# Separate job orders for the engines of an eight-core encoder block

### What is the reference?

```python
a = rmsnorm(h, g_mix[i]); z = a @ w_in[i]
q, k, v, zu, zv = jnp.split(z, splits, axis=-1)
attn_o = windowed_gqa(q, k, v, attn_sink[i])
sgu_o = chunked_sgu(zu, zv, sgu_ln_g[i], sgu_ln_b[i], sgu_w[i], sgu_b[i])
#   inside: mixed = einsum('hts,bnshc->bnthc', w_s, vv) + b_s.T[None, None, :, :, None];  gelu(zu) * mixed
merged = jnp.concatenate([rmsnorm(attn_o, g_attn_out[i]), rmsnorm(sgu_o, g_sgu_out[i])], axis=-1)
h = h + merged @ w_out[i]
c = rmsnorm(h, g_ffn[i]); gate, val = jnp.split(c @ w_up[i], 2, axis=-1)
gate = dwconv3_centred(gate, conv_w[i], conv_b[i])
h = h + (jax.nn.gelu(gate, approximate=True) * val) @ w_down[i]
pg = jax.nn.sigmoid(rmsnorm(h, g_ple[i]) @ w_ple_gate[i])
h = h + (p[i] @ w_ple_proj[i]) * pg
return rmsnorm(h, g_final)
```

### What does the change do?

Stage 1 gets one job list for each engine, in place of one for all. The rows of `hmid` are stored from ScalarE's queue; SyncE's keeps the loads of `x` and the transposes, with each load ahead of the transpose that it followed. The bias of the spatial unit leaves TensorE (a matmul of 512 columns a block) and is added by VectorE in eight instructions of 64 columns, in place of one of 512. For the embedding gate the rows are cast to bf16 unnormed, and the root of the mean square is applied as the scale of the tanh. The last block is worked in halves: it is turned by TensorE instead of a DMA transpose, and its gate, norm and store run in halves. The diff is cut to its core.

```diff
-STEADY = [("STORE_H", -4), ("KV", 0), ("SC", -1, 0), ("SC", -1, 1), ("NORM_SGU", -2), ("STATS", 1), ("MIX", -2), ("LN_B", -1), ("MASK", -1, 0),
-          ("MASK", -1, 1), ("Q", 0, 0), ("T", -2), ("Q", 0, 1), ("MIX", -1), ("LOAD_X", 4), ("MASK", -1, 2), ("SC", -1, 2), ("NORM_SGU", -1),
-          ("OUT", -3), ("MASK", 0, 0), ("SC", 0, 0), ("PV", -1), ("MASK", 0, 1), ("STORE_H", -3), ("SC", 0, 1), ("T", -1), ("NORM_ATT", -1),
-          ("MASK", 0, 2), ("SC", 0, 2), ("UVZ", 0), ("LN_A", 0), ("LN_B", 0), ("LOAD_XT", 2), ("UVZ", 1), ("RB", 1), ("PV", 0), ("OUT", -2),
-          ("LOAD_X", 5), ("NORM_ATT", 0), ("LN_A", 1)]
...
+STEADY = {
+    "PE": [("KV", 0), ("SC", -1, 0), ("SC", -1, 1), ("MIX", -2), ("Q", 0, 0), ("Q", 0, 1), ("MIX", -1), ("SC", -1, 2), ("OUT", -3), ("SC", 0, 0),
+            ("PV", -1), ("SC", 0, 1), ("SC", 0, 2), ("UVZ", 0), ("UVZ", 1), ("RB", 1), ("PV", 0), ("OUT", -2)],
+    "ACT": [("KV", 0), ("SC", -1, 0), ("STORE_H", -4), ("SC", -1, 1), ("NORM_SGU", -2), ("STATS", 1), ("SC", -1, 2), ("NORM_SGU", -1), ("SC", 0, 0),
+            ("SC", 0, 1), ("STORE_H", -3), ("SC", 0, 2), ("NORM_ATT", -1), ("UVZ", 0), ("UVZ", 1), ("NORM_ATT", 0)],
+    "DVE": [("KV", 0), ("MIX", -2), ("LN_B", -1), ("MASK", -1, 0), ("MASK", -1, 1), ("Q", 0, 1), ("MIX", -1), ("MASK", -1, 2), ("OUT", -3),
+            ("MASK", 0, 0), ("PV", -1), ("MASK", 0, 1), ("MASK", 0, 2), ("LN_A", 0), ("PV", 0), ("LN_B", 0), ("RB", 1), ("OUT", -2), ("LN_A", 1)],
+    "POOL": [("SCALE_UP",), ("SCALE_UP",), ("LOAD_UP",), ("NORM_SGU", -2), ("STATS", 1), ("NORM_SGU", -1), ("NORM_ATT", -1), ("SCALE_UP",),
+            ("SCALE_UP",), ("LOAD_XT", 2), ("LN_A", 0), ("SCALE_UP",), ("SCALE_UP",), ("SCALE_UP",), ("CAST",), ("NORM_ATT", 0), ("SCALE_UP",),
+            ("LN_A", 1)],
+    "SP": [("LOAD_X", 4), ("T", -2), ("LOAD_X", 5), ("T", -1)],
+}
+FIRST = {
...
+LAST_BLOCKS = [("TD", 28), ("NORM_P", 29), ("DN", 30, 0), ("TD", 29), ("DN", 30, 1), ("NORM_P", 30), ("G", 28, 0), ("G", 28, 1), ("P3", 28),
+               ("SQ_OUT", 28), ("TD", 30), ("G", 29, 0), ("G", 29, 1), ("P3", 29), ("SQ_OUT", 29), ("FINAL", 28), ("DN", 31, 0), ("ADD", 0),
+               ("G", 30, 0), ("G", 30, 1), ("P3", 30), ("TURN_LAST", 0), ("FINAL", 29), ("SQ_OUT", 30), ("DN", 31, 1), ("ADD", 1), ("FINAL", 30),
+               ("P3", 31), ("TURN_LAST", 1), ("G", 31, 0), ("G", 31, 1), ("GATED", 31), ("SQ_OUT", 31), ("FINAL", 31)]
...
+def mixing(engine):
+
+    jobs = [("SETUP",)]
...
-    jobs = order()
-    bank = banks_of(jobs)
+    ffn = feeding(sum(j[0] == "U" for j in LAST["PE"]))
+    jobs = {e: mixing(e) + ffn for e in ("PE", "ACT", "DVE", "POOL", "SP")}
+    bank = banks_of(jobs["PE"])
...
-                    q.wait_ge(bias_hi, 1)
-                    q.wait_ge(bslo_in, 16)
-                    pe.matmul(ps(b), bs2x, ind16, start=False, stop=True, skip_group_check=True).then_inc(mix_made)
+                        mm = pe.matmul(ps(b)[:, cs], wsT[:, hh, :], nn[:, cs], start=True, stop=True)
+                    mm.then_inc(mix_made)
...
+                elif name == "TURN_LAST":
+                    half, b = job[1], bank[job]
+                    take(b, (last_turned, half + 1))
+                    q.wait_ge(db_done, NBLK + half)
+                    for c in range(4 * half, 4 * half + 4):
+                        mm = pe.transpose(ps(b).bitcast(BF16)[:, c * 128:(c + 1) * 128], db_x[:, c * 128:(c + 1) * 128], ident)
+                    mm.then_inc(last_made)
...
+                elif name == "STORE_H":
+                    n = job[1]
+                    q.wait_ge(h_added, n + 1)
+                    act.dma_start(h_d[n * 128:(n + 1) * 128, :], x_r[n % 8]).then_inc(h_stored[n % 8], 16)
...
+                    if n < 2:
+                        q.wait_ge(h_stored[7], 16 * (NBLK // 8))
+                    q.wait_ge(r_done, gated)
+                    q.wait_ge(p_squared, p_squares)
+                    q.wait_ge(o_squared, o_squares)
+                    act.activation(sgj, hR_r[n % 4], AF.Square, accum_out=ss[:, 2, n:n + 1]).then_inc(p_squared)
+                    p_squares += 1
...
+                elif name == "TURN_LAST":
+                    half = job[1]
+                    q.wait_ge(last_made, half + 1)
+                    q.wait_ge(g_made, 2 * (NBLK - 3) + 2)
+                    act.activation(dT_x[:, 4 * half:4 * half + 4, :], ps(bank[job]).bitcast(BF16)[:, half * 512:half * 512 + 512].rearrange("p (c t) -> p c t", c=4),
+                                   AF.Copy).then_inc(last_turned)
...
+                    act.activation(sg, ps(bank["G", n, 0], 2), AF.Tanh, scale=ss[:, 2, n:n + 1]).then_inc(tanh_done)
...
-                    dve.tensor_tensor(sgo, ps(bank[job]), gvu_r[n % 2][:, 512:1024], ALU.mult).then_inc(sgo_done)
+                    q.wait_ge(bsT_in, 16)
+                    for hh in range(8):
+                        cs = slice(hh * 64, (hh + 1) * 64)
+                        mul = dve.scalar_tensor_tensor(sgo[:, cs], ps(bank[job])[:, cs], bsT[:, hh:hh + 1],
+                                                       gvu_r[n % 2][:, 512 + hh * 64:576 + hh * 64], ALU.add, ALU.mult)
+                    mul.then_inc(sgo_done)
...
+                elif name == "ADD":
+                    n, half = NBLK - 1, job[1]
+                    hs = slice(half * 512, half * 512 + 512)
+                    q.wait_ge(dn_made, 2 * n + 1 + half)
+                    q.wait_ge(hR_in[n % 4], 16 * (n // 4 + 1))
+                    dve.tensor_tensor(hR_r[n % 4][:, hs], ps(bank["DN", n, 0] + half), hR_r[n % 4][:, hs], ALU.add).then_inc(r_added)
+                elif name == "GATED":
+                    n = job[1]
+                    hR = hR_r[n % 4]
+                    q.wait_ge(p3_made, n + 1)
+                    q.wait_ge(db_done, n + 2)
+                    for half in range(2):
+                        hs = slice(half * 512, half * 512 + 512)
+                        q.wait_ge(tanh_done, n + 1 + half)
+                        dve.scalar_tensor_tensor(sg[:, hs], sg[:, hs], 1.0, ps(bank["P3", n] + half), ALU.add, ALU.mult).then_inc(s_done)
+                        q.wait_ge(s_done, n + 1 + half)
+                        dve.scalar_tensor_tensor(hR[:, hs], sg[:, hs], 0.5, hR[:, hs], ALU.mult, ALU.add).then_inc(r_done)
+                    q.wait_ge(r_done, n + 2)
+                    dve.tensor_tensor(last_f, hR, gfin_bc, ALU.mult).then_inc(f_done)
...
+                    pool.tensor_copy(db_of(n), hR_r[n % 4]).then_inc(db_done)
                     q.wait_ge(p_squared, n + 1)
-                    scaled_rows(db_of(n), hR_r[n % 4], ss[:, 2, n:n + 1], D, db_done)
+                    variance(ss[:, 2, n:n + 1], ss[:, 2, n:n + 1], D / 4, 4 * RMS_EPS)
+                    pool.tensor_tensor(ss[:, 2, n:n + 1], ss[:, 2, n:n + 1], nhalf[:, 0:1], ALU.pow).then_inc(p_rstd)
...
-                elif name == "STORE_H":
-                    n = job[1]
-                    q.wait_ge(h_added, n + 1)
-                    sp.dma_start(h_d[n * 128:(n + 1) * 128, :], x_r[n % 8]).then_inc(h_stored[n % 8], 16)
...
+                    n = job[1]
+                    q.wait_ge(f_done, n + 2)
+                    sp.dma_start(out_d[n * 128:(n + 1) * 128, 0:512], last_f[:, 0:512]).then_inc(out_stored[n % 4], 16)
+                    q.wait_ge(last_scaled, 1)
+                    sp.dma_start(out_d[n * 128:(n + 1) * 128, 512:1024], last_f[:, 512:1024]).then_inc(out_stored[n % 4], 16)
```

More of the change, by code:

```diff
@@ L89, in keys_of, with feeding @@
     return [j for j in range(3) if n // SB == (n - 1 + j) // SB]
-def order():
+def mixing(engine):
+    jobs = [("SETUP",)]
+    own = set(FIRST[engine]) | set(LAST[engine]) | {("LOAD_X", n) for n in range(8)} | {(a, i) for a in ("STATS", "LOAD_XT") for i in range(4)}
+    jobs += FIRST[engine]
+    fill = [(gi, part) for gi in range(5) for part in range(2)]
+    scales = [(gi, part, k) for gi in range(5) for part in range(2) for k in range(8)]
+    for i in range(NPAIR - 1):
+        for j in STEADY[engine]:
+            if j[0] == "LOAD_UP":
+                if i >= 4 and fill:
+                    jobs.append(("LOAD_UP", *fill.pop(0)))
+            elif j[0] == "CAST":
+                if i >= 4:
+                    jobs.append(("CAST", i - 4))
+            elif j[0] == "SCALE_UP":
+                if i >= 4 and scales and 80 - len(scales) < 72 - 8 * len(fill):
+                    jobs.append(("SCALE_UP", *scales.pop(0)))
+            else:
+                at = j[1] + (i if j[0] in OF_PAIRS else 2 * i)
+                if not (0 <= at < (NPAIR if j[0] in OF_PAIRS else NBLK)) or (j[0], at, *j[2:]) in own:
+                    continue
+                if j[0] in ("SC", "MASK") and j[2] not in keys_of(at):
+                    continue
+                jobs.append((j[0], at, *j[2:]))
+    if engine == "POOL":
+        while scales:
+            jobs.append(("SCALE_UP", *scales.pop(0)))
+    return jobs + LAST[engine]
+def feeding(begun):
     jobs, due, count = [], [], [0]
```

(177 more changed lines are left out.)

121 lines of the change are left out of this document (51 added, 70 removed), and 22 rows, old and new, of tables (FIRST, LAST).

### What did one profiled run look like?

How to read it: one execution, slowest core, us unless ns; L and a number is a source line. 1 busy time by engine, 2 the same in 40 slices (tenths; PEclk the granted TensorE clock), 3 DMA queues, 4 the chain that set the end, 5 groups by cost and what they waited for, 6 DMA issues and landing times.

```text
span 1551.7 us, 32774 instructions; the slowest of 8 cores (1533.7 to 1551.7 us)
## 1 busy us (share of the span) xinstructions
PE 1477.2 (95%) x10920; PEld 980.3 (63%) x10920; DVE 901.7 (58%) x1740; ACT 710.3 (46%) x1303; POOL 453.1 (29%) x838
## 2 busy tenths in 40 slices
PE   4899889999989999999999999999999999999996
PEld 3545545555547667585766758577685766758572
DVE  2766656566757466474655647456473755647464
ACT  3655655656554234252543526244252533525242
POOL 5555677887651111011111101111010210100101
PEclk9999999999999999999999999999999999999998
DMA  9549999998569404222240322313122230311122
GB/s 193 94 95 178 178 185 183 200 182 182 116 166 298 109 15 100 52 63 70 51 106 15 100 62 59 91 24 106 32 82 62 59 106 15 99 35 52 33 47 68
DMA packets 143830, 153.70 MB, mean 99 GB/s; under 512 B 103808, under 2 KB 116256, under 8 KB 142848
## 3 DMA queue, kind: packets, MB, share of 16 engines
q1 hardware_dynamic: 125360, 112.49, 27.7%
q0 software_dynamic: 18304, 39.11, 15.8%
HBM read 127.77 MB, written 40.89 MB: 109 GB/s over the span
## 4 chain that ended last, share of the span: by engine, by line
PE 72%; DVE 7%; DMA 7%; issue 6%; ACT 4%; POOL 3%; DVEq 0%; ACTq 0%; POOLq 0%; SPq 0%
PE ps L628 20%; PE ps L619 16%; PE ps L615 15%; PE ps L637 7%; PE ps L564 5%; DMA x<-x 4%; PE ps L598 4%; DMA hmid<-x 3%; PE ps L524 2%; DVE t L906 2%; DVE hR L936 1%; DVE sg L933 1%; ACT sg L748 1%; DVE uT L921 1%; PE ps L553 1%
## 5 line engine op out<-in xcount | busy, mean ns | idle before, releaser
L615 PE MATMUL ps<-cT,upg 128*128 128x258 bf16 x2816 | 374.3, 274 | 2.6 <-DVE upv L788 2.6
L619 PE MATMUL ps<-cT,upv 128*128 128x256 bf16 x2816 | 364.9, 273 | 3.0 <-DVE uT L921 3.0
L628 PE MATMUL ps<-dn,uT 128*128 128x512 bf16 x1408 | 309.0, 379 | 0.0
L615 PEld LDWEIGHTS ps<-cT,upg 128*128 128x128 bf16 x2816 | 275.1, 98 | 46.3 <-issue 2.8
L619 PEld LDWEIGHTS ps<-cT,upv 128*128 128x128 bf16 x2816 | 273.0, 97 | 42.2 <-issue 6.6
L955 POOL TENSOR_SCALAR ss<-ss 128x1 f32<-128x1 f32 (+1 forms) x112 | 21.6, 193 | 936.1 <-ACT sg L752 395.5
L726 ACT ACTIVATE t<-ps,convp 128x256 f32<-128x256 f32 x352 | 195.9, 560 | 210.2 <-PE ps L615 201.4
L628 PEld LDWEIGHTS ps<-dn,uT 128*128 128x128 bf16 x1408 | 137.8, 98 | 162.7
L906 DVE SCALAR_TENSOR_TENSOR t<-ps,convp,t 128x256 f32<-128x256 f32 x352 | 169.7, 482 | 104.3 <-ACT t L726 103.3
L908 DVE SCALAR_TENSOR_TENSOR t<-ps,convp,t 128x256 f32<-128x256 f32 x352 | 170.3, 484 | 38.0 <-DVE t L906 1.4
L733 ACT ACTIVATE ge<-t 128x256 bf16<-128x256 f32 x352 | 144.2, 410 | 58.4 <-DVE t L908 55.4
(11 more groups left out here) (117 smaller groups left out, 1493.5 us busy)
## 6 DMA issues: line engine op xcount, KB each, us to landing
hmid<-x SPq DMA_DIRECT2D x32, 512.0 KB, 9.0
hA<-hmid SPq DMA_DIRECT2D x32, 512.0 KB, 5.5
hR<-hmid SPq DMA_DIRECT2D x32, 512.0 KB, 4.4
out<-hR SPq DMA_DIRECT2D x32, 512.0 KB, 3.0
x<-x SPq DMA_DIRECT2D x26, 512.0 KB, 6.8
xT<-xT POOLq DMA_DIRECT2D x12, 512.0 KB, 12.4
w_down<-w_down POOLq DMA_DIRECT2D x11, 512.0 KB, 7.5
upg<-w_up POOLq DMA_DIRECT2D x4, 1024.0 KB, 14.5
```

Source lines behind the costliest of these rows:

```text
L615: mm = pe.matmul(ps(b)[:, 0:PW + 2], up[gi, 0][:, k, o:o + 128], cT[:, k, LH - 1:LH + PW + 1], start=k == 0, stop=k == 7)
L619: mm = pe.matmul(ps(b + 1)[:, 0:PW], up[gi, 1][:, k, o:o + 128], cT[:, k, LH:LH + PW], start=k == 0, stop=k == 7)
L628: mm = pe.matmul(ps(b), uT[:, ci, ts], dn_row(ci)[:, half * 512:half * 512 + 512], start=ci == 0, stop=ci == NFC - 1)
```

### How fast was the old version?

| what | value |
|---|---|
| timed runs | 1565.01 and 1789.43 us (median 1677.22) |
| profiled execution, its own time | 1553.23 us |
| its span, slowest core (core 7) | 1551.7 us |
| the eight cores' spans | 1533.7 to 1551.7 us |
| PE busy, whole span | 1477.2 us (95%) |
| DVE / ACT / POOL busy | 58% / 46% / 29% |
| PE busy, 0 to 40 us | 19.12 us |
| PE busy, 40 to 120 us | 32.13 + 37.98 = 70.11 us of 80 |
| PE busy, 120 to 440 us (eight slices) | 298.83 us of 320 |
| PE busy, 440 to 520 us | 72.90 us of 80 |
| PE busy, 560 to 1500 us | 937.02 us of 940 |
| PE busy, 1500 to 1552 us | 39.22 us of 52 |
| granted clock in 40 us slices of stage 1 | 0.91 in five of 14, 0.96 in three, 1.00 in six |

### Faster or slower?

Slower: a run takes 3.0% more time than it did.

The changed kernel took 1602.23 us (median of 11 runs), the kernel before 1553.9 us (median of 10): a ratio of 1.0303, with a 95% interval of 1.0275 to 1.0330. It is slower, by about 48 us. Some executions are disturbed and take longer; medians count them and ratios leave them out, which is why the first table has a median of 1677.22 us (runs of 1565.01 and 1789.43), and why a kernel further down has a median of 1585.6 us beside a ratio of 1.0109 (runs of 1567.83, 1576.86, 1594.35 and 1630.61).

What follows compares the result with a forecast made beforehand. The prediction took TensorE to bound both stages. It summed 7 + 9 + 3 + 3 + 4 - 1 = 25 us off the profiled execution's 1553, so 1528 us, range 1503 to 1556.

Steps and rivals of the forecast that it cites:

- Rows earlier, 9 us saved: Stage 1's steady pairs: loads ahead of their transposes and a separate store queue shorten x loads, saving 9 us, half ScalarE's wait.
- The stores' own queue, in the same 9 us: Stage 1's steady pairs: a separate queue for stores helps shorten each x load by some microseconds, within the 9 us.
- 3 us for the granted clock: Stage 1's steady pairs: 3 us more from the granted clock, which fell to 0.91 in slices with pauses.
- The bias matmul gone, 7 us saved, 1 us charged for VectorE: 32 blocks: dropping 0.21 us of TensorE each saves 7 us; VectorE's 0.5 us more a block is charged 1 us.
- Orders of their own for start and drain, 3 us saved: Start and drain of stage 1: separate engine orders recover 3 us of their idle time.
- The tail, 4 us saved: Last down projection's start to the end, 35 us: halves and a turn on TensorE take 4 us off.
- Almost nothing from the gate's unnormed rows in stage 2: Stage 2: TensorE is busy 937 of 940 us, so the gate from unnormed rows can bring almost nothing.
- The rival that the prediction named: Stage 1: stores behind ScalarE's exponentials, 1.5 us later for each of 28, stretch the store-and-load chain 42 us; about 1570 us.

### Why was the prediction wrong?

The forecast was 25 us less than before, 1528 us; the change cost 48 us. The main cause is SyncE's new order. The load of the next `x` now stands ahead of the DMA transpose that turns a block for the output projection. That one move, made alone in the kernel before, took 1.0198 times its time (interval 1.0154 to 1.0242): 31 us more. With that move alone taken back, the changed kernel's ratio to the kernel before fell from 1.0303 to 1.0109 (1.0032 to 1.0185).

**Rows earlier, 9 us saved: this step failed, and it holds the main cause.** It said that the load put ahead of its transpose would shorten ScalarE's waits of 17.1 us for `x` by half, with masks and P times V behind them. The waits fell even further, to 3.9 us, and with this move alone TensorE's wait for masked exponentials fell from 11.7 to 2.6 us on average over the cores, the 9 us of the forecast. But the step put at nothing what now stands behind the load. SyncE first waits for the store, then issues 512 KB of load, and the transpose follows 0.53 us later in the same queue. One such transpose took 20.33 us to land, the median rose from 3.6 to 7.0 us, and TensorE waited for transposed rows 39.6 us on average over the cores instead of 1.4 (31.4 with the move alone). With SyncE's wait kept and only the load issued behind the transpose, the changed kernel took 1.0174 times the kernel before instead of 1.0303. So the data ahead in the queue cost about 20 us of the 30 that the whole move is worth in the changed kernel, and what the wait itself adds is not measured apart.

The Trainium skill, page "DMA: Bandwidth & Descriptors", section "Queues, rings and completion order", says that each DMA engine consumes the descriptors of a queue in ring order. The trace agrees: the transpose 0.53 us behind a load landed after 20.33 us, where 3.6 us was the median before.

**The stores' own queue, in the same 9 us: wrong in sign.** It was to shorten the chain of store and load. With the stores alone moved to ScalarE's queue, the kernel before took 1.0068 times its time (1.0051 to 1.0084), 10 us more, with 9.8 us of waits for transposes where there had been 1.4. The stores landed after 8.5 us at the median, before 9.0, and the loads of `x` after 9.4 to 10.9 us, before 7.4 to 9.4. Why the transposes come later for it stays open.

**3 us for the granted clock: wrong in sign.** It was to come back as pauses went. The pauses grew, and between 120 and 440 us the granted clock on the slowest core is 0.92, before 0.97. With the load's place alone changed, the same matmuls of stage 1 kept TensorE busy for 448.3 us on average over the cores, before 442.0.

**The bias matmul gone, 7 us saved, 1 us charged for VectorE: wrong in sign.** With the bias alone moved, the kernel before took 1.0114 times its time (1.0059 to 1.0168), 9 to 26 us more. The 0.5 us a block that was estimated for VectorE is 0.94 us: a group of eight takes 1.63 us from first to last, one instruction of 512 columns 0.69 us. More important than the size is the place. "A third of stage 1 to spare" is an average of an engine that stands between TensorE's product and ScalarE's square, and behind that square stand the exponentials. P times V then waited 19.3 us for them, before 11.7, and the mixing matmul 5.4 us for rows that VectorE norms, before 2.0.

**Orders of their own for start and drain, 3 us saved: not shown.** In single profiles, averaged over the cores, the load's place, the stores' queue and the bias, each changed alone, lengthen stage 1 by 29.7, 7.2 and 10.2 us, 47.1 together, and the whole change by 44.4. That leaves 2.7 us saved for all else in stage 1, if the parts add up, which no run tested. By the timed ratios the three make 3.8%, 59 us, against 3.0% for the whole, with intervals too wide to tell a saving from parts that overlap.

**The tail, 4 us saved: missed.** Working the last block in halves, with its turn on TensorE, was to shorten it. From the last up projection to the end are 49.3 us before and 50.2 after. A gate of block 30 now runs between the halves of the last down projection. The cast of a half on GpSimd took 1.57 us where the chain waited for it, and the last gate's 16 matmuls took 5.31 us where 16 of the same matmuls took 3.45 us 14 us earlier: in those 5.4 us the granted clock is 0.68, so part of them ran at 1.2 GHz and part at 2.4, where it had been 1.00 in the 10 us before. TensorE had stood for 1.8 us, done four transposes in 0.40 us and stood for 0.8 us more.

**Almost nothing from the gate's unnormed rows in stage 2: about right.** Stage 2 became 2.7 us longer. The tanh with its scale read from a column takes 1.11 us, before 1.02, and TensorE waits 5.4 us for VectorE's products, before 3.0.

**The rival that the prediction named had the sign but another mechanism.** It put the time at 1570 us, by stores that wait behind ScalarE's exponentials and stretch the chain of store and load. Rows of `x` did not come late in the changed kernel (ScalarE waited 3.9 us for them); the transposes did. With the stores alone moved to ScalarE's queue, ScalarE waited 11.6 us for `x` on average over the cores, before 13.6.

### What carries over to other kernels?

In a queue that carries both bulk and small urgent transfers, the order is a choice of who waits. Before a load is moved ahead, find what was in the gap that it fills, and which engine stands behind that. A wait that a change removes is only gain if the transfer displaced has slack; here 12 us of ScalarE's waits were bought with 38 us of TensorE's, on average over the cores. And work moved off the busiest engine is priced by the chain that it now stands in, not by the mean idle share of the engine that takes it.

### What did the runs show of the hardware?

- A DMA transpose of one block (bf16, 128 by 1024) landed 3.0 us after issue at best, and up to 26.6 us in the changed kernel. The instruction itself, 1.2 us at the median on SyncE before and 1.3 us after, took up to 7.8 us there:

```profile
334.15 7.82 SPq L1274 DMA_TRANSPOSE mT<-mrg  x1
```

- Putting the stores alone on another engine's queue left their landing about as it was (a median of 8.5 us, before 9.0), while TensorE waited 9.8 us on average for the transposes, before 1.4, though these now shared their queue only with the loads. The 7.0 us of the stores in the changed kernel are not the queue's doing: with the stores on SyncE's queue and only the loads moved ahead it was 6.8. The Trainium skill, page "DMA: Bandwidth & Descriptors", section "Queues, rings and completion order", says that a DMA engine takes turns between the queues that have work, a packet at a time. The trace fits with that, but no run here separates it from other causes.
- Eight VectorE instructions of 64 f32 columns from PSUM took 1.63 us together, 2.4 times the 0.69 us of one with 512 columns, 0.20 us from one to the next. The Trainium skill, page "VectorE: DVE Perf Modes", section "The TRN2 errata — SBUF-src ops pay a fixed extra latency per instruction", tells of a fixed cost for each instruction that reads SBUF, whatever its size. The trace fits with that, for operands from PSUM and SBUF together, but it is no like-for-like comparison: the short instructions also add the bias.
